# RWKV pairs: the chunk transition and its additive term made for all chunks ahead of the chunk loop

### What does this kernel compute?

```python
def step(S, inp):
    r_t, w_t, k_t, v_t, kk_t, a_t = inp
    sa = jnp.einsum('bhvk,bhk->bhv', S, -kk_t)
    S = (S * w_t[:, :, None, :] + sa[..., None] * (kk_t * a_t)[:, :, None, :]
         + v_t[..., None] * k_t[:, :, None, :])
    return S, jnp.einsum('bhvk,bhk->bhv', S, r_t)
```

### Which lines change?

A third matrix `gt_tok` (the inverse times `a`, token-major) is made beside `gt` and `hh`. From it come, for all 16 chunks ahead of the sample step, `step = I + gt_tok^T b` and `added = decay (k v + b hh)`. The loop keeps one product `step S`, one update by VectorE, and the product of `S` for the output; all 16 states are kept in `states`. `u` and the outputs that need it are made for eight chunks at a time: the first half's `u` behind chunk 8's products, its outputs two chunks at a time in chunks 10 to 13, the second half behind the loop. ScalarE's decayed copy of the state goes away, and its copy of the state-made output waits for `ys_made` alone. The tiles are reused buffers, so nothing is allocated but the smaller `S`.

```diff
--- before.py
+++ after.py
+U_AT = (8, 16)
+
+
 def rwkv_pair(nc, g, d, ps, big, w2a, g2, kept, masks, i):
 
 
@@ -1200,8 +1203,7 @@
         vec = sb("sample_vec", [P, 5, NS])
         vs8 = sb("sample_v", [P, NS])
         dend = sb("chunk_decay", [P, NC])
-        S = sb("state", [P, 3, HD])
-        u = sb("u", [P, 2, 2, HD])
+        S = sb("state", [P, 1, HD])
         s8 = sb("sample_state", [P, NS, HD])
         t8 = sb("sample_tmp", [P, 2, NS, HD])
         p8 = sb("sample_prod", [P, NS, HD])
@@ -1213,6 +1215,7 @@
         a_tok, b_tok, k_tok, v_tok = spare
         inv_t, lt, mak, mrb, mrk = (x[:, 0:T] for x in (lw, cum, e_cum, e_neg, e_prev))
         gt, hh = kk[:, 0:T], ks[:, 0:T]
+        gt_tok, step, added, states = (x[:, 0:T] for x in (cum, e_cum, a, vs))
 
         def tokm(x):
             return x.rearrange("p (t h c) -> p t h c", t=TT, h=2)
...
-                pool.memset(S[:, 0, :], 0.0).then_inc(s.copied, 1)
...
@@ -1346,23 +1348,35 @@
                             dve.tensor_tensor(halves(inv, b), bank(2 + b), halves(inv, b), ALU.add).then_inc(s.x_taken, 1)
                         dve.tensor_tensor(halves(inv_t, b), bank(4 + b), halves(inv_t, b), ALU.add).then_inc(s.xt_taken, 1)
 
+                def take_u(half):
+                    dve.wait_ge(s.u_made, half + 1)
+                    to = tokm(hh)[:, 4 * half:4 * half + 4, :, :]
+                    dve.tensor_tensor(to, ps[:, 4:6, 256 * half:256 * half + 256].rearrange("p h (t c) -> p t h c", c=HD), to, ALU.add).then_inc(s.u_taken, 1)
+
+                dve.memset(states[:, 0:HD], 0.0).then_inc(s.s_zero, 1)
+                for cp in two:
+                    dve.wait_ge(s.m_made, cp + 1)
+                    dve.tensor_tensor(tokm(step)[:, :, cp, :], bank(cp), idb, ALU.add).then_inc(s.m_taken, 1)
+                for cp in two:
+                    dve.wait_ge(s.n_made, cp + 1)
+                    dve.tensor_tensor(tokm(added)[:, :, cp, :], bank(2 + cp), dend[:, cp:NC:2].unsqueeze(2).to_broadcast([P, TT, HD]),
+                                      ALU.mult).then_inc(s.n_taken, 1)
+                dve.wait_ge(s.n_taken, 2)
+                dve.wait_ge(s.s_zero, 1)
                 dve.wait_ge(s.s8_in, 16)
                 sample_step(dve, link, s, g, ps, s8, t8, p8, sa, vec, vs8, tmp)
 
-                dve.wait_ge(s.g_taken, 6)
                 for c in range(NC):
-                    dve.wait_ge(s.u_made, c + 1)
-                    rows = slice(64 * (c % 2), 64 * (c % 2) + 64)
-                    if c >= 2:
-                        dve.wait_ge(s.y_made, c - 1)
-                    dve.tensor_tensor(u[rows, (c // 2) % 2, :, :], ps[rows, 4:6, 0:HD],
-                                      tokm(hh)[rows, c // 2, :, :], ALU.add).then_inc(s.u_taken, 1)
                     dve.wait_ge(s.s_made, c + 1)
-                    dve.wait_ge(s.decayed, c + 1)
-                    dve.scalar_tensor_tensor(S[:, (c + 1) % 2, :], ps[:, 6 + c % 2, 0:HD], dend[:, c:c + 1], S[:, 2, :],
-                                             ALU.mult, ALU.add).then_inc(s.s_taken, 1)
+                    after = states[:, (c + 1) * HD:(c + 2) * HD] if c + 1 < NC else S[:, 0, :]
+                    dve.scalar_tensor_tensor(after, ps[:, 6 + c % 2, 0:HD], dend[:, c:c + 1],
+                                             tokm(added)[:, c // 2, c % 2, :], ALU.mult, ALU.add).then_inc(s.s_taken, 1)
+                    if c == U_AT[0] + 1:
+                        take_u(0)
+                take_u(1)
 
                 dve.wait_ge(s.y_taken, 1)
+                dve.wait_ge(s.y_made, NC)
                 for cp in two:
                     y = tokm(tmp[:, 0:T])[:, :, cp, :]
                     link(dve.tensor_tensor(y, y, bank(2 + cp), ALU.add))
@@ -1410,18 +1424,13 @@
                             act.wait_ge(s.xt_made, 2 * (lvl - 1))
                         act.activation(halves(prod, b), bank(b), ACT.Copy).then_inc(s.p_taken, 1)
 
-                for n, dst in enumerate((gt, prod, hh)):
+                for n, dst in enumerate((gt, prod, gt_tok, hh)):
                     for b in two:
                         act.wait_ge(s.g_made, 2 * n + b + 1)
 
                         to = tokm(dst)[:, :, b, :] if n == 0 else halves(dst, b)
-                        act.activation(to, bank(2 * n + b), ACT.Copy).then_inc(s.g_taken, 1)
-                for c in range(NC):
-
-                    if c:
-                        act.wait_ge(s.s_taken, c)
-                    act.activation(S[:, 2, :], S[:, c % 2, :], ACT.Copy, scale=dend[:, c:c + 1]).then_inc(s.decayed, 1)
-                act.wait_ge(s.y_made, NC)
+                        act.activation(to, bank((0, 2, 6, 4)[n] + b), ACT.Copy).then_inc(s.g_taken, 1)
+                act.wait_ge(s.ys_made, NC)
                 act.activation(tmp[:, 0:T].rearrange("p (b c) -> p b c", b=2), ps[:, 0:2, :], ACT.Copy).then_inc(s.y_taken, 1)
                 act.wait_ge(s.rows_t, 1)
                 act.activation(s_rows[:, :], ps[0:HD, 5, 0:P], ACT.Copy).then_inc(s.rows_c, 1)
@@ -1527,17 +1536,33 @@
                             last = pe.matmul(ps[hpr, cp, tt * C:(tt + 1) * C], a_tok[cpr, m], inv_t[cpr, m],
                                              start=True, stop=True)
                     last.then_inc(s.g_made, 1)
-                for n, (l, r) in enumerate(((mak, v_tok), (inv_t, prod))):
+                pe.wait_ge(s.act_steps, 5)
+                pe.wait_ge(s.tok_copied, 4)
+                for n, (l, r) in enumerate(((mak, v_tok), (inv_t, a_tok), (inv_t, prod))):
                     for b in two:
-                        if n:
+                        if n == 2:
                             pe.wait_ge(s.g_taken, 3 + b)
                         for at, cp, hp, _, tt, h in blocks(b):
                             m = slice(tt * P + h * 64, tt * P + h * 64 + 64)
-                            last = pe.matmul(ps[cp, 2 * (n + 1) + b, at], l[cp, m], r[cp, m], start=True, stop=True)
+                            last = pe.matmul(ps[cp, (2, 6, 4)[n] + b, at], l[cp, m], r[cp, m], start=True, stop=True)
                         last.then_inc(s.g_made, 1)
 
-                pe.wait_ge(s.act_steps, 5)
-                pe.wait_ge(s.tok_copied, 4)
+                def by_parity(first, pairs, done):
+                    for cp in two:
+                        cpr = slice(64 * cp, 64 * cp + 64)
+                        for tt in range(TT):
+                            for h in two:
+                                m = slice(tt * P + h * 64, tt * P + h * 64 + 64)
+                                for n, (l, r) in enumerate(pairs):
+                                    last = pe.matmul(ps[64 * h:64 * h + 64, first + cp, tt * C:(tt + 1) * C], l[cpr, m], r[cpr, m],
+                                                     start=n == 0, stop=n == len(pairs) - 1)
+                        last.then_inc(done, 1)
+
+                pe.wait_ge(s.g_taken, 6)
+                by_parity(0, [(gt_tok, b_tok)], s.m_made)
+                pe.wait_ge(s.g_taken, 8)
+                by_parity(2, [(k_tok, v_tok), (b_tok, hh)], s.n_made)
+
                 for n in range(5):
                     pe.wait_ge(s.spread, n + 1)
                     if n >= 2:
@@ -1545,39 +1570,50 @@
                     pe.matmul(ps[:, 6 + n % 2, :], g.blockones[:, :], t8[:, n % 2, :, :].rearrange("p b k -> p (b k)"),
                               start=True, stop=True).then_inc(s.spread_made, 1)
                 pe.wait_ge(s.spread_used, 5)
-                pe.wait_ge(s.g_taken, 6)
-                pe.wait_ge(s.copied, 5)
+                def state(c, h):
+                    return states[64 * h:64 * h + 64, c * HD:(c + 1) * HD]
+
+                def chunk_u(half):
+                    for at, cp, hp, cols, tt, h in blocks(half):
+                        last = pe.matmul(ps[cp, 4 + h, tt * HD:(tt + 1) * HD], gt[hp, cols], state(2 * tt + (cp.start // 64), h), start=True, stop=True)
+                    last.then_inc(s.u_made, 1)
+
+                def chunk_y(c):
+                    cpr = slice(64 * (c % 2), 64 * (c % 2) + 64)
+                    for h in two:
+                        m = slice(c // 2 * P + h * 64, c // 2 * P + h * 64 + 64)
+                        y = ps[64 * h:64 * h + 64, 2 + c % 2, c // 2 * C:(c // 2 + 1) * C]
+                        pe.matmul(y, v_tok[cpr, m], mrk[cpr, m], start=True, stop=False)
+                        last = pe.matmul(y, hh[cpr, m], mrb[cpr, m], start=False, stop=True)
+                    last.then_inc(s.y_made, 1)
+
+                pe.wait_ge(s.m_taken, 2)
+                pe.wait_ge(s.n_taken, 2)
+                pe.wait_ge(s.s_zero, 1)
                 for c in range(NC):
-                    tt, cp = c // 2, c % 2
-                    cpr = slice(64 * cp, 64 * cp + 64)
-                    ub = (c // 2) % 2
                     cols = slice(c * C, (c + 1) * C)
                     if c:
                         pe.wait_ge(s.s_taken, c)
```

(38 more changed lines are left out.)

### Where does the old version spend its time?

The page is one execution under the profiler, slowest core; times in us unless marked ns, Lnnn a source line. Parts: engine busy times, 40 slices in busy tenths (PEclk is TensorE's granted clock), DMA queues, the critical chain, the costliest instruction groups (busy, mean ns, idle before and its releaser), DMA issues. The chain is left out here.

```text
span 4378.1 us, 64120 instructions
## 1 busy us (share of the span) xinstructions
PE 3683.7 (84%) x26728; PEld 3057.3 (70%) x26728; DVE 1796.9 (41%) x2024; ACT 1059.9 (24%) x1562; POOL 1084.5 (25%) x580
## 2 busy tenths in 40 slices
PE   7981567767887789999998997888887779999998
PEld 6980446656756358888886995444476469999998
DVE  2009544554224057677773004666721531111112
ACT  3112121222223031111112113555523331111111
POOL 2111301110211047877773210000011022122221
PEclk8996767767999789999998998999998989999999
DMA  3110000001220947777762124777722111111111
GB/s 115 49 28 5 4 7 7 5 4 66 83 87 20 334 162 244 242 251 246 247 229 79 44 61 178 268 298 291 273 78 99 56 35 48 49 48 44 49 45 63
DMA packets 323639, 496.65 MB, mean 113 GB/s; under 512 B 24206, under 2 KB 219035, under 8 KB 322840
## 3 DMA queue, kind: packets, MB, share of 16 engines
q1 hardware_dynamic: 208256, 423.22, 27.3%
q10 hardware_dynamic: 115096, 69.29, 5.3%
HBM read 465.80 MB, written 26.68 MB: 112 GB/s over the span
## 5 line engine op out<-in xcount | busy, mean ns | idle before, releaser
L567 POOL TENSOR_TENSOR w_lo<-w_raw,w_hi 128x1024 fp32r<-128x1024 f32 (+1 forms) x136 | 317.2, 2333 | 900.0 <-ACT w_hi L612 900.0
L419 POOL TENSOR_TENSOR w_lo<-w_raw,w_hi 128x1024 fp32r<-128x1024 f32 (+1 forms) x78 | 168.3, 2162 | 1343.0 <-ACT w_hi L397 1343.0
L718 PE MATMUL ps<-h_ffn_hi,w_hi 128*128 128x344 f32 (+1 forms) x1760 | 444.8, 350 | 10.9 <-DVE h_ffn_lo L311 7.0
L718 PE MATMUL ps<-h_ffn_lo,w_hi 128*128 128x344 f32 (+1 forms) x1760 | 442.4, 349 | 0.0
L718 PE MATMUL ps<-h_ffn_hi,w_lo 128*128 128x344 f32 (+1 forms) x1760 | 441.1, 348 | 0.0
L612 ACT ACTIVATE w_hi<-w_raw 128x1024 fp32r<-128x1024 f32 (+1 forms) x136 | 140.8, 1036 | 1207.4 <-PE ps L718 1204.2
L606 POOL TENSOR_TENSOR k_ring<-k_ring,query_rows 128x1024 f32<-128x1024 f32 x160 | 399.6, 2522 | 2.1 <-DMA k_ring<-in_cache_sb_k 2.1
L656 DVE TENSOR_REDUCE cache_logits<-k_ring 128x16 f32<-128x1024 f32 x256 | 307.7, 1220 | 136.0 <-POOL k_ring L606 132.8
L718 PEld LDWEIGHTS ps<-h_ffn_hi,w_hi 128*128 128x128 f32 x1760 | 310.1, 189 | 47.9 <-issue 10.3
L718 PEld LDWEIGHTS ps<-h_ffn_lo,w_hi 128*128 128x128 f32 x1760 | 312.3, 189 | 27.8
L718 PEld LDWEIGHTS ps<-h_ffn_hi,w_lo 128*128 128x128 f32 x1760 | 309.1, 188 | 27.8
(11 more groups left out here) (497 smaller groups left out, 6849.0 us busy)
## 6 DMA issues: line engine op xcount, KB each, us to landing
k_ring<-in_cache_sb_k SPq DMA_DIRECT2D x256, 512.0 KB, 4.5
v_ring<-in_cache_sb_v SPq DMA_DIRECT2D x256, 512.0 KB, 6.3
w_raw<-in_w_ffn_gate ACTq DMA_DIRECT2D x44, 512.0 KB, 4.0
w_raw<-in_w_ffn_up ACTq DMA_DIRECT2D x44, 512.0 KB, 3.9
w_raw<-in_w_ffn_down ACTq DMA_DIRECT2D x40, 512.0 KB, 3.5
w_raw<-in_w_in_ab SPq DMA_DIRECT2D x22, 512.0 KB, 3.8
ahead_w<-in_w_ffn_gate SPq DMA_DIRECT2D x5, 2048.0 KB, 20.2
ahead_w<-in_w_ffn_up SPq DMA_DIRECT2D x5, 2048.0 KB, 19.9
```

The source lines that it names most:

```text
L419: pool.tensor_tensor(W[m % 2].lo[:, :, :], raw[m % 2][:, :, :], W[m % 2].hi[:, :, :].bitcast(F32), ALU.subtract).then_inc(s.w_low, 1)
L567: eng.tensor_tensor(block_of(W[j % 2].lo, j), block_of(raw[j % 2], j), block_of(W[j % 2].hi, j).bitcast(F32), ALU.subtract).then_inc(s.w_l ...
L718: last = pe.matmul(ps[:, (q % slots) * nb + n, 0:w], wp, xp[:, n * w:(n + 1) * w], start=k == 0 and a == 0, stop=k == kt - 1 and a == 2)
```

### How long did it take before?

| what | value |
|---|---|
| median of 3 executions | 4378.31 us (4375.2 to 4384.27) |
| the profiled execution, its own time | 4379.75 us |
| span of its trace | 4378.1 us |
| mean granted TensorE clock | 0.905 |
| PE busy | 3683.7 us, 84% |
| DVE busy | 1796.9 us, 41% |
| ACT busy | 1059.9 us, 24% |
| POOL busy | 1084.5 us, 25% |
| chunk loop of the first pair | 563.7 to about 591.7 us |
| first and last product of the loop in the four pairs | 563.7 and 1040.7 us |

### What did the forecast say?

Waits, not any engine's throughput, were taken to bound each pair; 10.0 - 11.0 + 3.3 - 1.7 = +0.6 us a pair, +2.4 in four, with a late-rising clock in some turns, gave 4382 us, 8 in 10 within 4364 to 4402.

### Faster or slower?

The kernel after takes 4355.74 us in the median of 6 executions (4354.11 to 4365.53), the kernel before, timed beside it, 4378.77 us in the median of 6 (4370.11 to 4384.27).

The account below looks back on a forecast made before the run.

Parts of the forecast that it names:

- no change the likeliest: Whole kernel: a time within 0.2% of before got the highest chance, 0.41, against faster 0.24 and slower 0.35.
- The links: Chunk loop: one dependent trip of about 0.87 us a chunk instead of two, 13.9 us left of 28.0 us.
- The work ahead: Ahead of the chunk loop: four more groups of 32 small products and VectorE's work start the sample step 10.0 us later.
- The late products: In the loop: 1.5 + 0.2 + 1.4 us; behind it: products and an addition, 4.3 us full clock, 7.1 half.
- one group of 32 products at 2.04 us: Price unit at full clock; four more such groups ahead of the loop were charged 8.1 us.
- The clock behind the loop: Behind the loop: expected full, since chunks 8 to 13 are dense and dense work raised it within about 4 us earlier.
- The head sums: Behind the loop: their 3.40 us shrink by 1.7 us a pair at the full clock.
- The sum: Per pair: 10.0 - 11.0 + 3.3 - 1.7 = +0.6 us, +2.4 in four pairs.
- The way to the faster side: Loop: shorter link from an early high clock, mid-loop work hidden under VectorE, 3 us less a pair, 4368 us; faster 0.24.
- The other rival: Whole kernel: the clock never rises, plus 6 us a pair, 4403 us; chance of slower 0.35.

### Why was the prediction wrong: small products were priced at one rate, and the rate depends on their order?

The forecast was 4382 us (4364 to 4402), no change the likeliest; the kernel took 4355.74 us for 4378.77 us, ratio 0.9952 (0.9939 to 0.9966). The cause of the measured gain is that the chunk loop lost one of its two dependent trips between TensorE and VectorE: from first to last update it fell from 26.3 to 13.05 us a pair. With one trip a chunk put back and all else kept, the loop was back at 25.7 us and the kernel took 4424.11 us. Half the products of the old loop taken away left the old kernel where it was, at 4380.55 us. That the forecast did not see the gain comes from what it charged against it.

- **The links: right.** The forecast was one link of 0.87 us a chunk rather than two. The trace after has 0.58 us from product to VectorE and 0.28 us of work, and 0.44 us instead of 0.58 in the last links, at the full clock.
- **The work ahead, forecast +10.0 us a pair: right in kind, 1.5 us too much.** The sample step began 8.5 us later. The 96 products on transition and additive term took about 5.2 us from 554.31 us of the span on where 6.1 were charged. With them and their evictions left out the kernel took 4336.09 us, and the stretch ahead fell by 5.9 us a pair, so this cost is on the path.
- **The late products (the products of u and of the outputs that the change made late), forecast 3.1 us in the loop and 4.3 us behind it: the step that failed.** The prediction took one group of 32 products at 2.04 us, 0.03 us a record at the full clock and 0.06 at half, as the price of any 32. A quarter of the array is named here by the half of the partitions that a product's operands lie in and the half that its output goes to. That group uses two of the four 64x64 quarters; the late products rotate through all four, and their records start twice as often, 0.027 us apart at half clock and 0.016 at full. Besides, the forecast added the products to the links as if none of it hid in a wait. In the loop they added 0.6 us to the links, not 3.1, and links at the full clock gave that back: the loop was as long with them (13.05 us) as without them (13.0 us). The stretch behind it took 2.8 us, 1.5 us more than before rather than 3.3; the records of its 48 products started within 0.5 us (u) and 1.1 us (outputs), where the price was 3.1. Reordered so that two quarters work in turn, with the same products, banks and places, they added 2.5 us to the links and brought the kernel to 4380.97 us, and the gain was gone. Part of those 25 us is the clock, which stayed at half there; how much could not be kept apart.
- **The clock behind the loop, forecast full: it came true, but the reason did not hold.** The reason was that the chunks with late work would be dense. From 580 to 584 us TensorE was busy for 3.83 of 4 us in the kernel after and for 3.84 in the kernel with the two-quarter order; behind this stretch the clock rose in the first and stayed at 0.50 in the second. So it was in part luck that it rose.
- **The head sums, forecast 1.7 us shorter in every pair: too much.** They ran at the full clock in two pairs (3.56 us from the first final addition to the centred output) and at half in the other two (5.24 us, for 5.0 before), 0.6 us shorter on average. The late work in the loop does not decide it either: with all of it moved behind the loop the mean was 4.3 us for 4.4.
- **The sum.** 10.0 - 11.0 + 3.3 - 1.7 = +0.6 a pair was forecast; 8.5 - 14.3 + 1.5 - 0.6, with +0.2, -0.4 and -1.0 in stretches whose instructions did not change, gave -6.1. The two largest misses have the price of the late products as their main source: of the 3.3 us in the loop it is 2.5 us, and links at the full clock are another 0.5 to 0.6; of the 1.8 us behind the loop it is about 1.5. The -1.0 ahead of the inverse is unexplained and may be scatter.
- **The way to the faster side, named as the rival at 4368 us,** held in that the loop's extra work did not lengthen it. It went further than the rival's 3 us a pair. The other rival, a clock that never rises, adds up to 4405 us by its own terms (0.6 + 6 us a pair), not 4403; the clock rose in every pair.

The Trainium skill, "TensorEngine Tiling (Array Packing)", Key Properties, says that different tiles of the array can load weights and multiply in parallel. By that rule, the order of products over the quarters counts, and the trace agrees: at half clock 0.027 us a record with four quarters in turn, 0.043 to 0.054 with two.

### What carries over to other kernels?

Where a loop is paced by dependent trips between two engines, count the trips and not the busy time: work moved out of the trip is worth its latency, and independent work put back into the wait costs little as long as it fits (here 0.6 us a pair for half of the late products). Price small products by the quarters of the array that they use in turn, read from a group with the same pattern of operand partitions, output partitions and banks; the order of the same products, with the clock that came with it, was worth as much as the whole change here. Then ask what the denser stream brings: a stop without a visible reason, as below, or another clock behind it.

### What did the runs show of the hardware?

- **Quarters.** 64x64 float32 records start about 0.027 us apart at the full clock where the operands stay in one half of the partitions and the output goes to the lower and the upper half in turn, and 0.016 us apart where even and odd chunks rotate through all four quarters; at half clock 0.043 to 0.054 and 0.027 us. Two quarters that lie across, with operands and output in the same half and the halves in turn, are no faster: 0.029 us at the full clock, (2.04 - 0.22) / 62, in the group that the prediction took its price from.
- **Banks.** In every order here that rotates through four quarters, each half of the operand partitions also writes a PSUM bank of its own, and in the group across both halves write one bank. Another bank alone does not raise the rate: in the loop before, at half clock, three products in a row on one quarter wrote three banks, and their six records started 0.107 us apart (574.52 to 575.06 us). Whether four quarters reach their rate with both halves in one bank was not tested.
- **A stop of 1.1 to 1.4 us without a releaser.** It appeared in each of the four pairs once the prepared products went at 0.016 us a record, and not in the kernel after at 0.027 us. In that stretch the instruction queue brought a packet of about 0.02 MB at a time, one between 551 and 553 us and the next between 555 and 556 us. That TensorE outran its instructions is one guess; no run tested it, and no packet came between 556 and 561 us, while TensorE stood still (to 558.01 us) and went on. The cause is open. The Trainium skill, "Advanced Engine Details and Errata", ISA Cache, gives a cache line of 16 KB as 256 instructions, and the packets of 0.02 MB agree with that size. By it, if each record and each weight load is one instruction, a line would hold 128 records with their weight loads, which at 0.016 us are gone in an estimated 2.0 us.
- **The clock.** Before, it stayed at 0.50 through a loop with TensorE busy for 25.4 of 28.4 us. After, it rose at about 584 us, with the late products in four-quarter order and TensorE busy for 3.83 of 4 us from 580 to 584; with the same products in two-quarter order it stayed at 0.50, busy for 3.84 of 4 us in the same stretch. Busy time as the profile shows it did not tell these apart. With a second link it stayed at 0.50 from the loop to the head sums, and the stretches behind the loop took about 3.9 us a pair longer than after.
